# A hybrid encoder's mixer: gates, branch products and their sum computed with tokens as output rows

### What does this kernel compute?

```python
def hybrid_mixer(xn, rows, w_in, b_in, rpb, conv_w, conv_b, wa, ba, wx, bx, lam, w_branch, w_out):
    proj = xn @ w_in + b_in                      # 1024 -> 6144 columns, the last 3072 are gates
    q, k, v, u_f, u_x, u_g, gates = jnp.split(proj, SPLITS, axis=-1)
    y_a = neighbourhood_attention(q, k, v, rpb, rows)
    y_b = fourier_mix(u_f)
    y_c = recurrent_branch(u_x, u_g, conv_w, conv_b, wa, ba, wx, bx, lam)
    br = jnp.stack([y_a, y_b, y_c], axis=2)
    y_br = jnp.einsum('bskc,kcd->bskd', br, w_branch)          # 512 -> 1024 for each branch
    g = jax.nn.sigmoid(gates).reshape(b, s, N_BRANCH, d)
    merged = jnp.sum(g * y_br, axis=2)
    return merged @ w_out
```

### What does the change do?

The gates and the branch products take the form with activations stationary and 512 weight columns moving. The gate bias, which now differs along a row, is loaded as a row on every partition, and ScalarE copies it into PSUM ahead of the group; the group's first matmul accumulates on it. The gated branch products are summed with tokens on the partitions, the sum of two of the three now one group earlier, and TensorE turns the sum by transposes before it is split and multiplied by the output weights. Besides, the scores wait for the read of PSUM (s_read, f2_read) where they waited for later results, and the copy of finished attention rows stands ahead of the exponentials on ScalarE and ahead of the normalisation on VectorE.

```diff
         gflat = gates[:, :, :].rearrange("p c s -> p (c s)")
+        by_token = gflat.rearrange("p (t n) -> p t n", t=TT)
...
+
+        def gate_columns(g):
+
+            return slice(512 * (g - GATE0), 512 * (g - GATE0) + 512)
...
-                load_row(norm_ffn_g, l * D, evac_d, evacs(DVE_EVACS, l, GROUPS.index(V)))
+                for j in range(3):
+                    if j:
+                        load_row(b_in, l * IN_COLS + BR * GATE0 + D * j, seeded, 6 * l + 2 * j)
+                    else:
+                        load_row(b_in, l * IN_COLS + BR * GATE0, evac_d, evacs(DVE_EVACS, l, GROUPS.index(V)))
+                load_row(norm_ffn_g, l * D, seeded, 6 * l + 6)
...
+
+            def seed(l, j):
+
+                n = len(GROUPS) - 6 + j
+                act.wait_ge(row_in, 16 * (6 * l + 2 + j // 2))
+                act.wait_ge(evac_a, evacs(ACT_EVACS, l, n - 2))
+                act.wait_ge(evac_d, evacs(DVE_EVACS, l, n - 2))
+                for t in range(TT):
+                    ins = act.activation(ps[:, 2 * (n % 2) + t, :], row[:, BR * (j % 2):BR * (j % 2) + BR], ACT.Copy)
+                ins.then_inc(seeded, 1)
...
                         else:
-
-                            for m in range(4):
-                                gb = col2[:, O_GB + 24 * l + 4 * (g - GATE0) + m:O_GB + 24 * l + 4 * (g - GATE0) + m + 1]
-                                i = act.activation(gates[:, 4 * (g - GATE0) + m, :],
-                                                   ps[:, b0 + m // 2, SEQ * (m % 2):SEQ * (m % 2) + SEQ],
-                                                   ACT.Tanh, scale=0.5, bias=gb)
+                            for t in range(TT):
+                                i = act.activation(by_token[:, t, gate_columns(g)], ps[:, b0 + t, :], ACT.Tanh, scale=0.5)
                         i.then_inc(evac_a, 1)
+                    if 22 <= k < U_IN - 4 and k % 4 == 2:
+                        seed(l, (k - 22) // 4)
...
+                            else:
+
+                                act.wait_ge(yb_l, l + 1)
...
+                    if j >= 4 and j % 2 == 0 and j - 3 < NA:
+                        hp = (j - 3) // 2
+                        act.wait_ge(av_ps, NA * l + j - 2)
+                        act.activation(yh[:, hp, :], ps[:, 6, 0:SEQ], ACT.Copy).then_inc(ya_h, 1)
                     if 0 <= j < NA:
                         act.wait_ge(s_max, NA * l + j + 1)
                         for hh in range(2):
                             ins = act.activation(p_t[:, j % 2, hh, :], p_t[:, j % 2, hh, :], ACT.Exp,
                                                  bias=nmax[:, j % 2, hh:hh + 1], accum_out=rsum[:, j % 2, hh:hh + 1])
                         ins.then_inc(p_exp, 1)
-                    if j >= 4 and j % 2 == 0 and j - 3 < NA:
-                        hp = (j - 3) // 2
-                        act.wait_ge(av_ps, NA * l + j - 2)
-                        act.activation(yh[:, hp, :], ps[:, 6, 0:SEQ], ACT.Copy).then_inc(ya_h, 1)
                     for dg in range(2):
-                        if k == U_IN + 6 * (dg + 1) + 1:
-                            for b in range(2):
-                                act.wait_ge(merged, 4 * l + 2 * dg + b + 1)
-                                at = 1024 * dg + 512 * b
-                                act.activation(xhf[:, at:at + 512], gflat[:, at:at + 512],
+                        if k == U_IN + 6 * (dg + 1) + (3, 2)[dg]:
+                            for t in range(TT):
+                                act.wait_ge(mt_ps, TT * (2 * l + dg) + t + 1)
+                                act.activation(xh[:, 4 * dg:4 * dg + 4, P * t:P * t + P],
+                                               ps[:, (4, 0)[dg] + t, :].rearrange("p (c s) -> p c s", c=4),
                                                ACT.Copy, scale=0.5).then_inc(mh_ok, 1)
...
-                    dve.tensor_scalar(col2[:, O_GB + 24 * l:O_GB + 24 * l + 24],
-                                      col[:, l * NB + 4 * GATE0:l * NB + 4 * GATE0 + 24], 0.5, None, ALU.mult)
...
-                        link(i)
+                        i.then_inc(f2_read, 1)
+                        dve.wait_ge(f2_read, l + 1)
...
-                        link(dve.tensor_tensor(p_t[:, b2, :, :].rearrange("p h (r c) -> p h r c", r=ROWS),
-                                               ps[:, 4:6, 0:SEQ].rearrange("p h (r c) -> p h r c", r=ROWS), bias, ALU.add))
+                        dve.tensor_tensor(p_t[:, b2, :, :].rearrange("p h (r c) -> p h r c", r=ROWS),
+                                          ps[:, 4:6, 0:SEQ].rearrange("p h (r c) -> p h r c", r=ROWS), bias,
+                                          ALU.add).then_inc(s_read, 1)
+                        dve.wait_ge(s_read, NA * l + j + 1)
                         link(dve.tensor_reduce(smax[:, b2, :], p_t[:, b2, :, :], AX_X, ALU.max))
                         dve.tensor_scalar(nmax[:, b2, :], smax[:, b2, :], -1.0, None, ALU.mult).then_inc(s_max, 1)
+                    if j >= 4 and j % 2 == 0 and j - 3 < NA:
+                        hp = (j - 3) // 2
+                        dve.wait_ge(ya_h, 4 * l + hp + 1)
+                        dve.tensor_tensor(yl[:, hp, :], ps[:, 6, 0:SEQ], yh[:, hp, :].bitcast(F32),
+                                          ALU.subtract).then_inc(ya_l, 1)
...
-                    if j >= 4 and j % 2 == 0 and j - 3 < NA:
-                        hp = (j - 3) // 2
-                        dve.wait_ge(ya_h, 4 * l + hp + 1)
-                        dve.tensor_tensor(yl[:, hp, :], ps[:, 6, 0:SEQ], yh[:, hp, :].bitcast(F32),
-                                          ALU.subtract).then_inc(ya_l, 1)
...
-                        for b in range(2):
-                            at = br * 2048 + 1024 * dg + 512 * b
-                            i = dve.scalar_tensor_tensor(out=gflat[:, at:at + 512], in0=gflat[:, at:at + 512],
-                                                         scalar=1.0, in1=ps[:, 2 * (n % 2) + b, :],
+                        a, b, c = (slice(D * i + 512 * dg, D * i + 512 * dg + 512) for i in range(3))
+                        q = (a, b, c)[br]
+                        for t in range(TT):
+                            i = dve.scalar_tensor_tensor(out=by_token[:, t, q], in0=by_token[:, t, q],
+                                                         scalar=1.0, in1=ps[:, 2 * (n % 2) + t, :],
                                                          op0=ALU.add, op1=ALU.mult)
                         i.then_inc(evac_d, 1)
                         if nb % 3 == 2:
                             dve.wait_ge(evac_d, evacs(DVE_EVACS, l, n))
-                            for b in range(2):
-                                at = 1024 * dg + 512 * b
-                                i = dve.tensor_tensor(gflat[:, 2048 + at:2048 + at + 512], gflat[:, 2048 + at:2048 + at + 512],
-                                                      gflat[:, 4096 + at:4096 + at + 512], ALU.add)
+                            for t in range(TT):
+                                i = dve.tensor_tensor(by_token[:, t, a], by_token[:, t, a], by_token[:, t, b], ALU.add)
+                            i.then_inc(merged, 1)
+                        elif nb % 3 == 1:
+                            dve.wait_ge(evac_d, evacs(DVE_EVACS, l, n))
+                            for t in range(TT):
+                                i = dve.tensor_tensor(by_token[:, t, b], by_token[:, t, b], by_token[:, t, c], ALU.add)
                             link(i)
-                            for b in range(2):
-                                at = 1024 * dg + 512 * b
-                                dve.tensor_tensor(gflat[:, at:at + 512], gflat[:, at:at + 512],
-                                                  gflat[:, 2048 + at:2048 + at + 512], ALU.add).then_inc(merged, 1)
                     for dg in range(2):
-                        if k == U_IN + 6 * (dg + 1) + 1:
-                            for b in range(2):
-                                dve.wait_ge(mh_ok, 4 * l + 2 * dg + b + 1)
-                                at = 1024 * dg + 512 * b
-                                dve.scalar_tensor_tensor(out=xlf[:, at:at + 512], in0=gflat[:, at:at + 512], scalar=0.5,
-                                                         in1=xhf[:, at:at + 512].bitcast(F32), op0=ALU.mult,
+                        if k == U_IN + 6 * (dg + 1) + (3, 2)[dg]:
+                            for t in range(TT):
+                                at = (slice(None), slice(4 * dg, 4 * dg + 4), slice(P * t, P * t + P))
+                                dve.wait_ge(mh_ok, TT * (2 * l + dg) + t + 1)
+                                dve.scalar_tensor_tensor(out=xl[at], in0=ps[:, (4, 0)[dg] + t, :].rearrange("p (c s) -> p c s", c=4),
+                                                         scalar=0.5, in1=xh[at].bitcast(F32), op0=ALU.mult,
```

(45 more changed lines are left out.)

### What did one profiled run look like?

The page is one execution under the profiler, slowest core; times in us unless marked ns, Lnnn a source line. Parts: engine busy times, 40 slices in busy tenths (PEclk is TensorE's granted clock), DMA queues, the critical chain, the costliest instruction groups (busy, mean ns, idle before and its releaser), DMA issues.

```text
span 1123.9 us, 19230 instructions
## 1 busy us (share of the span) xinstructions
PE 1102.4 (98%) x6846; PEld 966.7 (86%) x6846; DVE 869.7 (77%) x1064; ACT 720.6 (64%) x978; POOL 53.3 (5%) x29
## 2 busy tenths in 40 slices
PE   7999999999999999999999999999999999999996
PEld 6989999989999998989989987878888888888884
DVE  6975985865554457667785768999999999999996
ACT  6367664464444446356665457887878888887874
POOL 0200000000000000200000000101010101101010
PEclk9999999999999999999999999999999999999998
DMA  9955445565555757845445459999999999999951
GB/s 304 247 170 156 138 145 189 179 195 186 187 168 169 222 184 203 215 152 184 133 132 188 169 211 398 394 382 353 358 368 348 384 333 393 328 394 339 391 210 40
DMA packets 139500, 276.47 MB, mean 246 GB/s; under 512 B 26608, under 2 KB 26928, under 8 KB 139440
## 3 DMA queue, kind: packets, MB, share of 16 engines
q1 hardware_dynamic: 136976, 267.20, 70.2%
q0 software_dynamic: 2304, 8.39, 2.1%
q10 hardware_dynamic: 160, 0.07, 0.0%
HBM read 273.52 MB, written 2.10 MB: 245 GB/s over the span
## 4 chain that ended last, share of the span: by engine, by line
PE 85%; DVE 7%; ACT 4%; issue 3%; DMA 0%; DVEq 0%; ACTq 0%
PE ps L1443 26%; PE ps L1445 25%; PE ps L1444 25%; DVE w_lo L900 2%; PE ps L1616 1%; DVE yl L900 1%; ACT w_hi L514 1%; PE ps L1769 1%; PE ps L1840 1%; PE ps L1644 1%; PE ps L1590 1%; PE ps L1534 1%; ACT p_t L695 1%; PE ps L1655 1%; DVE small L1107 0%
## 5 line engine op out<-in xcount | busy, mean ns | idle before, releaser
L900 DVE TENSOR_TENSOR w_lo<-raw,w_hi 128x1024 fp32r<-128x1024 f32 x268 | 326.9, 1235 | 155.6 <-ACT w_hi L514 153.6
L514 ACT ACTIVATE w_hi<-raw 128x1024 fp32r<-128x1024 f32 x268 | 281.4, 1059 | 180.5 <-PE ps L1445 179.9
L1443 PE MATMUL ps<-xh,w_hi 128*128 128x256 f32 x960 | 274.5, 286 | 0.0
L1444 PE MATMUL ps<-xl,w_hi 128*128 128x256 f32 x960 | 271.6, 283 | 0.0
L1445 PE MATMUL ps<-xh,w_lo 128*128 128x256 f32 x960 | 271.6, 283 | 0.0
L1443 PEld LDWEIGHTS ps<-xh,w_hi 128*128 128x128 f32 x960 | 184.1, 192 | 2.6 <-issue 2.1
L1444 PEld LDWEIGHTS ps<-xl,w_hi 128*128 128x128 f32 x960 | 184.1, 192 | 0.4
L1445 PEld LDWEIGHTS ps<-xh,w_lo 128*128 128x128 f32 x960 | 184.0, 192 | 0.0
L1443 PE MATMUL ps<-w_hi,xh 128*128 128x512 f32 x432 | 171.0, 396 | 1.1 <-DVE xl L927 0.6
L1445 PE MATMUL ps<-w_hi,xl 128*128 128x512 f32 x432 | 168.4, 390 | 0.0
L1444 PE MATMUL ps<-w_lo,xh 128*128 128x512 f32 x432 | 168.3, 390 | 0.0
(11 more groups left out here) (231 smaller groups left out, 1585.4 us busy)
## 6 DMA issues: line engine op xcount, KB each, us to landing
mix<-in_moe_w_gu_dram SPq DMA_DIRECT2D x112, 512.0 KB, 7.7
raw<-in_w_in_dram SPq DMA_DIRECT2D x96, 512.0 KB, 4.3
raw<-in_moe_w_gu_dram SPq DMA_DIRECT2D x80, 512.0 KB, 6.0
mix<-in_moe_w_down_dram SPq DMA_DIRECT2D x80, 512.0 KB, 5.7
raw<-in_ffn_w_gu_dram SPq DMA_DIRECT2D x48, 512.0 KB, 4.1
raw<-in_w_branch_dram SPq DMA_DIRECT2D x24, 512.0 KB, 3.6
raw<-in_ffn_w_down_dram SPq DMA_DIRECT2D x24, 512.0 KB, 4.6
raw<-in_w_out_dram SPq DMA_DIRECT2D x16, 512.0 KB, 3.6
```

The costliest lines, as they stand in the source:

```text
L514: act.activation(halves(u)[0], src, ACT.Copy).then_inc(hi_done, 1)
L900: dve.tensor_tensor(w_l, place(u)[0], w_h.bitcast(F32), ALU.subtract).then_inc(lo_done, 1)
L1443: mm(dst, ah, bh, start=first, stop=False, skip_group_check=True)
L1444: mm(dst, ah, bl, start=False, stop=False, skip_group_check=True)
```

### How fast was the old version?

| | us |
|---|---|
| median of 3 runs (1126.09 to 1130.11) | 1126.17 |
| profiled execution | 1125.66 |
| its span | 1123.9 |
| PE (TensorE matmuls) busy | 1102.4 (98%) |
| PEld (weight loads, overlapped) busy | 966.7 (86%) |
| DVE (VectorE) busy | 869.7 (77%) |
| ACT (ScalarE) busy | 720.6 (64%) |

### What was predicted before the run?

The prediction took TensorE to bound the kernel where the change acts. Its terms, -11.5 (wider matmuls) + 4.6 (turning the sum) - 1.4 (attention rows first), summed to -8.3 us, so 1118 us, range 1113 to 1123 us.

### What happened to the run time?

The edit hardly moved the run time (+0.36%).

The changed kernel takes 1132.18 us (median of 6 runs, 1128.7 to 1133.96) against 1126.13 us; the ratio to the kernel before is 1.0036, 95% interval 1.0021 to 1.0051. So it is not faster; it is longer by 0.36% in the first set, and in the second by 0.16%, with an interval that reaches 1. Most runs of every kernel, the one before included, come with a mean granted clock either of 0.996 or so or of about 0.991, the latter some 3 to 5 us longer and unevenly spread over the sets (five of the changed kernel's six runs above have it); at 0.996 and above the kernel before took 1125.6 to 1126.6 us and the changed one 1126.9 to 1128.8 us, so the change itself costs some 1.5 us there.

The account below looks back on a forecast made before the run.

Parts of the forecast that it names:

- The step that failed: ScalarE, gate stage: two bias copies a group, near 0.6 us each, have two units of time ahead, expected off the path.
- The rival in the prediction: Gate groups: twelve each wait for two late copies, 14.4 us, making 1132 us; only chance given: 0.05 slower by over 0.5%.
- Moving 72 units to 512-wide matmuls: TensorE, gate and branch units of both layers: twelve fewer starts a unit save 0.16 us each, 11.5 us less.
- Turning the sum: TensorE, summed branch products: eight transposes four times over, about 1.15 us each time with the switch, 4.6 us more.
- Taking the attention rows first: Attention stage: removes TensorE's wait for finished rows, 0.7 us in each layer, 1.4 us less.

### Why was the prediction wrong?

The prediction was 1118 us, faster; measured were 1132.18 us against 1126.13 us, ratio 1.0036 (1.0021 to 1.0051).

**The main cause** is a wait on ScalarE that the prediction held to be off the path. The bias copies wait for a bias row, which is loaded only after the value group has been evicted. At the first copy of each layer ScalarE stands for it, 4.6 us in the first layer and 5.5 us in the second, and as ScalarE runs in order the square root of the forward recurrence stands behind it: it starts at 88.9 us where it started at 83.65 us. That delay passes through VectorE's scan and ScalarE's next gates into the attention stage, where VectorE reads the first scores 4.9 us behind TensorE in place of 0.75 us. From there TensorE waits for VectorE and ScalarE block after block: 7.1 us in the two layers where it waited 1.4 us. Two runs show the cause. With the first copy moved behind the square root, and nothing else, these waits are 1.8 us, the stretch from the first gate unit to the first branch unit takes 85.7 us in each layer in place of 89.0 and 89.9 us, and the profiled span is 1117.6 us in place of 1126.4 us (ratio to the kernel before 0.9960, interval 0.9946 to 0.9975). With every copy in its place but the row loaded some 30 us earlier, the waits are 1.8 us and the stretch 85.7 us as well, and the ratio is 0.9934 (0.9917 to 0.9950). The profiled spans then add up: 1123.9 us before, 6.3 us gained where the row is not in the way, 7.6 us lost to it, and 1.2 us more that is nearly all one wait for a transfer among the experts, make 1126.4 us. That is 2.5 us longer; of the 6 us between the two medians this cause accounts for no more.

**The step that failed** is the sentence that the copies "have two units of time ahead of the group, so I expect them off the path". It asked when TensorE needs the copy, and that part held: no wait of TensorE for a copy is in the trace. It did not ask what stands behind the copy on ScalarE, nor when the row can land. The landing was priced by nothing: the row was asked for at 79.8 us and used at 86.5 us. The rival in the prediction, twelve gate groups that each wait 1.2 us for their copies, looked at the same wrong place, TensorE's side of the copy; that its 1132 us is also the time measured is chance.

**The terms of the sum**, as the changed kernel and the one with the copy moved show them:
- Moving 72 units to 512-wide matmuls was put at 11.5 us. Two gate units between attention inserts went from 5.93 to 5.65 us, 0.14 us a unit, 6.7 us for 48 units; the twelve branch units of a layer from 34.65 to 32.92 us (21.94 + 10.98), 3.5 us for both layers. That is 10.2 us.
- Turning the sum was put at 4.6 us, 1.15 us for eight transposes, where the trace that it read had 0.41 us for four. Eight took 0.79 us, four times over 3.2 us. In branches and output projection this eats the gain: that stretch of the first layer takes 56.04 us before and 55.97 us after.
- Taking the attention rows first was to remove 1.4 us of waits. With the row out of the way 1.8 us remain, so the term gave nothing in the time; but with the old order put back into the changed kernel the wait for these rows was 4.2 us in place of 1.1 us, and the time 1132.98 us.
- Together 10.2 - 3.2 - 0.4 = 6.6 us; the span shrank by 6.3 us, from 1123.9 to 1117.6 us. So the trade on TensorE was sized within 2 us of the forecast 8.3 us; what turned a gain into a loss was ScalarE's order.

**Why the same wait was nearly free without the change.** The kernel before with only a wait of ScalarE for its next row at that step grew from 1123.9 to 1125.0 us of span. There the square root was 3.4 us late, and 2.05 us of that fell into time in which the next gates waited for TensorE anyway. The change delays it by 5.3 us, puts a second copy of 1.1 us into the same chain and shortens the distance between score blocks from 6.6 to 6.3 us; how much each of the three adds was not run apart.

The Trainium skill, page "TensorE: Matmul & The Clock Gate", section "Back-to-back issue gap", gives as the gap of an isolated matmul 262 cycles with 256 columns and 518 with 512, at 2.4 GHz; an estimate from these figures is that twelve wide ones save 72 cycles on 24 narrow ones, 0.03 us a unit. The traces differ and decide: starts are 0.120 and 0.227 us apart, and a gate unit gained 0.14 us. The Trainium skill, page "ScalarE: Activation LUTs", section "What ACT_TABLE_LOAD costs", gives 1283 ns for a table load and some 1380 ns of drain besides. The trace agrees on the load, 1.28 us ahead of the delayed square root; the drain is not there on either side, as the load starts at 87.62 us, 0.02 us behind the end of the copies (86.48 + 1.12), and the square root at 88.92 us, 0.02 us behind the end of the load.

What was not tried: gate units and branch products were not run apart from each other, so their shares are read from the traces alone; and the old order of the attention rows was put back only with the late row in place.

### What carries over to other kernels?

When a change gives an engine a new instruction that waits, ask not only who needs its result, but what stands behind it in that engine's order and what that feeds: an engine that is busy 64% of the span can still carry the path. A load that is asked for only when its buffer comes free lands later still, here 4.8 to 7.6 us after it was asked for; either load into something that is free earlier, or put its reader behind the work that is due first. And before a bottleneck engine is made faster, look at how far behind its partners run in the tightest stage: here VectorE ran up to 6 us behind score blocks that stood 6.6 us apart and more, which left little room for a delay.

### What did the runs show of the hardware?

A wait of TensorE can be followed by a stretch at the lower clock, which costs besides. With the attention rows in their old order TensorE waited 2.08 us for them, ran 12 small attention matmuls and the first two of a unit, and then was granted 1.2 GHz for 3.4 us: units' matmuls started 0.43 us apart in place of 0.227 us. Timeline of PE in that kernel:

```profile
144.95 0.66 PE L1676 MATMUL ps<-pt_t,mix 128*64 128x128 f32 x8 [2.08 <-DVE yl L1143]
145.54 0.66 PE L1687 MATMUL ps<-cst,p_t 128*128 128x128 f32 x4
145.95 0.48 PE L1466 MATMUL ps<-w_hi,xh 128*128 128x512 f32 x1
...
147.44 0.63 PE L1467 MATMUL ps<-w_lo,xh 128*128 128x512 f32 x1
147.87 0.63 PE L1468 MATMUL ps<-w_hi,xl 128*128 128x512 f32 x1
...
150.13 0.39 PE L1468 MATMUL ps<-w_hi,xl 128*128 128x512 f32 x1
150.36 0.40 PE L1466 MATMUL ps<-w_hi,xh 128*128 128x512 f32 x1
```

The same happened at this place in the second layer, and each stretch made the kernel some 1.5 us later. The two profiles of the changed kernel, with waits of 1.0 us at most there, hold no such stretch in their attention stages. That the wait is what lowered the clock is inferred from these two places of one profile.

The routing stage between the second mixer and the experts, which the change does not touch, can run at 1.2 GHz too: in the profile of the kernel with the row loaded early it did so for 10.2 us. Busy time by stretch, with PE, PEld, DVE, ACT, POOL, then granted clock, DMA share and GB/s:

```profile
660.00:671.00 11.00, 11.00 (x75) 9.22 (x74) 8.80 (x24) 5.96 (x9) 1.58 (x3) 1.00 1.05 389
671.90:682.20 10.30, 10.30 (x39) 9.24 (x39) 6.65 (x18) 4.36 (x6) 0.00 (x0) 0.50 1.04 407
682.20:690.00 7.80, 7.80 (x36) 6.45 (x35) 6.99 (x8) 7.76 (x10) 0.00 (x0) 1.00 1.05 392
```

TensorE's work there before the clock fell was a row of small matmuls with 8 to 64 output columns, with three of 512 among them; the profile of the kernel before ran this stage at full clock. That this one stretch is what makes the other runs with a mean clock near 0.991 longer fits their numbers, and the kernel before has such runs as well, but only one was profiled, so it is not shown for the rest.
